# The 288-step complex recurrence of an S5 scan: products merged into one operation, pairs split into two halves

## The chip, the cores and the metric

The kernel runs on the 8 cores of one Trainium2 chip. Each core computes one batch element from start to end; nothing passes between the cores. The metric is the device time of the slowest core in microseconds (us), lower is better.

## The reference, cut to what matters

Two layers of a diffusion backbone run over 2048 latent tokens and 256 context tokens. Each layer has a mixer (a diagonal complex state space model S5, a gated convolution and a Conformer convolution) and a mixture of 16 SwiGLU experts. The change lies in the scan of S5:

```python
def linear_scan(lam_bar, bu):
    a = jnp.broadcast_to(lam_bar, (1,) + bu.shape[1:])
    _, h = lax.associative_scan(_linear_combine, (a, bu), axis=1)   # h[t] = lam_bar * h[t-1] + bu[t], complex
    return h
...
    for direction in range(2):
        ...
        h_c = linear_scan(lam_bar, bu_c)                 # context
        bu = bu.at[:, 0].add(lam_bar * h_c[:, -1])
        h = linear_scan(lam_bar, bu)                     # latent tokens
        y = y + jnp.real(jnp.einsum('bsgp,gnp->bsgn', h, c_mat)).reshape(bsz, seq, D_S5)
```

With 2 directions, 32 groups and 64 states there are 4096 complex states. They lie on 128 partitions in 32 columns, each a pair (real, imaginary), so that one state of the whole scan is a tile of 128x64 values.

## The kernel before, in words

A scan over 2304 tokens is cut into 288 chunks of 8 tokens (`NCH`). In each layer it takes three stages.

- **Pass 1** (`emit_B`, `emit_C`): TensorE projects, VectorE scans inside each chunk, and GpSimd writes the last value of each chunk into `XZ`, a bf16 table of 32 columns x 289 slots x 2.
- **The chain** (the loop `for k in range(NCH)` in `build_nc`, which the change touches): one state `z` is carried over the 288 chunks, `z <- lambda^8 * z + x[k]`, a complex multiplication by a constant and an addition. A step depends on the one ahead of it. `ZP[0]` and `ZP[1]` hold `z` in turns; `LRR` and `LII` hold the real and the imaginary part of the constant, each written twice so that it stands beside both members of a pair. The first operation makes `CA = z * LRR`, the second `CB = z * LII`, the third adds `x[k]` to `CA`, and the fourth and fifth make the new real part (`CA.re - CB.im`) and imaginary part (`CA.im + CB.re`). These five are VectorE's. GpSimd then copies the new state, as bf16, back to the slot of `XZ`.
- **Pass 2** (`gen_pair2` and the matmuls after it): TensorE multiplies the carried states by output matrices and VectorE adds the result to `YACC`. A barrier over all engines stands between chain and pass 2.

In layer 0 a barrier and a call of `emit_mod` stand between pass 1 and the chain. It multiplies the conditioning vector by the modulation weights of layer 1, loads these weights (25 MB) in two halves, and its last operation on GpSimd is an addition of 2x3072. The `MEMSET` of `ZP[0]`, on GpSimd, is queued behind that addition, and the chain's first operation waits for it.

The order on each engine is the order of the code. `Sched.op` appends an operation to its engine's list, with a wait on the counting semaphore of each engine that wrote or read one of its named keys last. The chain's keys are `ZP0r`, `ZP0i`, `ZP1r`, `ZP1i`, `CA` and `CB`. VectorE waits for its own results too (semaphore `c_dve`), unless a later count has been waited for already; only TensorE is left out of that. Engines run their lists in order: an instruction behind a waiting one waits too. Line 213 is the one line of the helper `TT` (tensor_tensor), line 238 that of `CP` (copy, cast) off ScalarE, 241 that of matmul, 251 that of memset, whoever calls them; all tiles of SBUF are called `arena`.

Of the kernel before, what the change touches and what calls it, by code (L numbers as in the profile page):

```python
# [11 lines left out]
ALU = mybir.AluOpType  # L12
# [132 lines left out]
def build_nc(dbg=False, stop=None):  # L145
# [29 lines left out]
    with ExitStack() as st:  # L175
# [10 lines left out]
        def alloc(cols, dt=F32, shape=None):  # L186
            c32 = cols if dt == F32 else (cols + 1) // 2
            c32 = (c32 + 7) // 8 * 8
            o = bump[0]
            bump[0] += c32  # L190
            assert bump[0] <= limit[0], (bump[0], limit[0])
            v = arena[:, o:o + c32]
            if dt != F32:
                v = v.bitcast(dt)
            v = v[:, 0:cols]
            return v

        def r3(v, b):
            return v.rearrange("p (a b) -> p a b", b=b)

        def r4(v, b, c):
            return v.rearrange("p (a b c) -> p a b c", b=b, c=c)
# [9 lines left out]
        def TT(eng, out_, a, b, op, reads, writes):  # L212
            S.op(eng, lambda e: e.tensor_tensor(out=out_, in0=a, in1=b, op=op), reads, writes)  # L213
# [20 lines left out]
        def CP(eng, out_, in_, reads, writes):  # L234
            if eng == 'act':
                S.op('act', lambda e: e.copy(out=out_, in_=in_), reads, writes)  # L236
            else:
                S.op(eng, lambda e: e.tensor_copy(out=out_, in_=in_), reads, writes)  # L238
# [11 lines left out]
        def MEMSET(eng, ap, val, writes):  # L250
            S.op(eng, lambda e: e.memset(ap, val), (), writes)  # L251
# [27 lines left out]
        for l in range(L):  # L279
# [162 lines left out]
            LRR = alloc(64); LII = alloc(64); LRR3 = r3(LRR, 2); LII3 = r3(LII, 2)  # L442
# [23 lines left out]
            XZ = alloc(32 * 289 * 2, BF16); XZ4 = r4(XZ, 289, 2)  # L466
# [182 lines left out]
                S.barrier()  # L649
                emit_mod(1, [UT.bitcast(F32)[:, 0:3072], CN[:, 0:3072]], MODSB1, BM1, 'L1')  # L650
            ZP = [alloc(64), alloc(64)]
            CA = alloc(64); CB = alloc(64)
            MEMSET('pool', ZP[0], 0.0, ['ZP0r', 'ZP0i'])
            CA3 = r3(CA, 2); CB3 = r3(CB, 2)
            CH_E = 'dve'
            for k in range(NCH):
                zp = ZP[k % 2]; zn = ZP[(k + 1) % 2]
                zpk = f'ZP{k % 2}'; znk = f'ZP{(k + 1) % 2}'
                zn3 = r3(zn, 2)
                xk = XZ4[:, :, k + 1, :]  # L660
                TT(CH_E, CA3, r3(zp, 2), LRR3, ALU.mult, [zpk + 'r', zpk + 'i', 'LRR'], ['CA'])
                TT(CH_E, CB3, r3(zp, 2), LII3, ALU.mult, [zpk + 'r', zpk + 'i', 'LII'], ['CB'])
                TT(CH_E, CA3, CA3, xk, ALU.add, ['CA', 'XZ'], ['CA'])
                TT(CH_E, zn3[:, :, 0], CA3[:, :, 0], CB3[:, :, 1], ALU.subtract, ['CA', 'CB'], [znk + 'r'])
                TT(CH_E, zn3[:, :, 1], CA3[:, :, 1], CB3[:, :, 0], ALU.add, ['CA', 'CB'], [znk + 'i'])
                CP('pool', xk, zn3, [znk + 'r', znk + 'i'], ['XZ' + str(k)])
            if stop == 'chain':
                break
            S.barrier()
# [454 lines left out]
```

How the kernel before makes its waits and increments, by code:

```python
                def body(engine, ops=ops):  # L136
                    for waits, fn, s, inc in ops:
                        for (ws, wv) in waits:
                            engine.wait_ge(self.sem[ws], wv)
                        if fn is not None:
                            fn(engine).then_inc(self.sem[s], inc)
```

## Time and profile before

| | |
|---|---|
| time, median of 2 runs | 7222.49 us (7172.33 to 7272.66) |
| the profiled execution's own time | 7108.54 us |
| its span on the slowest core (7) | 7107.0 us; the others from 7085.6 us on |
| VectorE busy | 51%, 8058 instructions |
| TensorE busy | 60%, 27716 matmuls |
| ScalarE, GpSimd busy | 18%, 23% |
| mean DMA rate | 48 GB/s |

The span is the time from a core's first instruction to its last. The profiled execution was 114 us below the median of the timed runs. Busy shares are means over stages that differ: pass 1 has TensorE and VectorE in turns, the chain has VectorE with GpSimd alone, the experts have TensorE ahead. The stage of the chain occurs twice, once in each layer.

### The profile page before, as it was taken

The numbers are of one execution on the slowest core, as the hardware profiler recorded it, in microseconds if no ns is written. First come the engines' busy times: TensorE is split into PE (matmuls) and PEld (weight loads), VectorE is DVE, ScalarE is ACT, GpSimd is POOL, SyncE is SP. The second block draws the span as 40 slices with busy tenths as digits, with TensorE's granted clock in tenths as the row PEclk, the third lists the DMA queues.
The fourth block names the chain that finished last, engine by engine and source line by source line (L and its number), as shares of the span: only waits on it lengthen the run. The fifth ranks groups of instructions, "written<-read, shape, count | busy, mean of one in ns | idle before, by whom it ended". The sixth has DMA issues, their size and how long they took to land.

```text
span 7107.0 us, 89099 instructions; the slowest of 8 cores (7085.6 to 7107.0 us)
## 1 busy us (share of the span) xinstructions
PE 4296.2 (60%) x27716; PEld 2707.5 (38%) x27716; DVE 3659.2 (51%) x8058; ACT 1260.3 (18%) x2090; POOL 1667.0 (23%) x1910
## 2 busy tenths in 40 slices
PE   4469997007464568888802599950446446888860
PEld 0268883007231333333301488850433214333320
DVE  0267772776334325555532477777734251555553
ACT  0323331000222220000012233320021212100001
POOL 0244441221201310000033344432211032110013
PEclk9678888559776579999955689875777766999985
DMA  7200004000203221111023000000021132111112
GB/s 188 85 7 1 1 2 143 1 1 8 89 7 104 93 71 54 54 54 48 19 89 101 12 1 1 2 1 1 2 69 33 45 110 77 66 60 54 54 45 74
DMA packets 180097, 341.88 MB, mean 48 GB/s; under 512 B 53984, under 2 KB 119776, under 8 KB 175328
## 3 DMA queue, kind: packets, MB, share of 16 engines
q1 hardware_dynamic: 134016, 236.98, 10.5%
q10 hardware_dynamic: 35584, 58.72, 2.5%
q0 software_dynamic: 10032, 40.47, 1.9%
q8 instruction: 231, 3.78, 0.2%
q14 instruction: 234, 1.92, 0.1%
HBM read 300.40 MB, written 45.19 MB: 49 GB/s over the span
## 4 chain that ended last, share of the span: by engine, by line
PE 47%; DVE 25%; issue 9%; DMA 6%; POOL 5%; ACT 4%; DVEq 1%; another core or an unknown queue 1%; SPq 1%; ACTq 0%; POOLq 0%
PE ps L241 43%; DVE arena L213 20%; PE ps L245 4%; POOL arena L213 4%; ACT arena L232 2%; DVE arena L248 2%; DMA arena<-xs 2%; DVE arena L222 2%; DMA arena<-w_mod 2%; ACT arena L236 1%; DVEq L139 1%; POOL arena L251 1%; DMA arena<-w_o 1%; DVE arena L492 1%
## 5 line engine op out<-in xcount | busy, mean ns | idle before, releaser
L241 PE MATMUL ps<-arena 128*128 128x64 bf16 (+6 forms) x25676 | 3876.8, 319 | 1627.9 <-DVE arena L213 1076.7
L241 PEld LDWEIGHTS ps<-arena 128*128 128x128 bf16 (+2 forms) x25676 | 2375.8, 116 | 3127.3 <-issue 2422.7
L213 DVE TENSOR_TENSOR arena<-arena,ps 128x512 f32<-128x512 f32 (+3 forms) x1956 | 1273.1, 667 | 1182.6 <-PE ps L241 1109.7
L213 DVE TENSOR_TENSOR arena<-arena 128x64 f32<-128x64 f32 (+4 forms) x4568 | 1262.2, 316 | 1089.5 <-DMA arena<-xs 289.2
L213 POOL TENSOR_TENSOR arena<-arena 128x1024 f32<-128x1024 f32 (+1 forms) x214 | 530.4, 2481 | 2081.5 <-DVE arena L213 1539.0
L245 PE MATMUL ps<-arena 128*128 128x128 f32 (+2 forms) x2040 | 434.3, 378 | 955.5 <-POOL arena L213 677.3
L238 POOL CAST arena<-arena 128x64 bf16<-128x64 f32 (+1 forms) x682 | 372.2, 546 | 2160.6 <-PE ps L241 1401.1
L238 POOL COPY arena<-arena 128x64 bf16<-128x64 bf16 (+3 forms) x738 | 562.5, 767 | 870.7 <-DVE arena L248 726.9
L248 DVE TENSOR_TENSOR_SCAN arena<-arena 128x512 bf16<-128x512 f32 (+1 forms) x640 | 678.4, 1121 | 152.2 <-ACT arena L236 151.9
L245 PEld LDWEIGHTS ps<-arena 128*128 128x128 f32 (+2 forms) x2040 | 341.3, 203 | 1044.4 <-issue 1043.5
L236 ACT COPY arena<-ps 128x512 f32<-128x512 f32 (+3 forms) x862 | 472.7, 551 | 1125.0 <-PE ps L241 978.5
L232 ACT ACTIVATE arena<-ps 128x512 f32<-128x512 f32 (+1 forms) x310 | 176.8, 570 | 1668.5 <-PE ps L241 1634.7
L236 ACT CAST arena<-ps 128x512 bf16<-128x512 f32 (+2 forms) x542 | 304.8, 563 | 803.0 <-PE ps L245 757.0
L232 ACT ACTIVATE arena<-arena 128x1024 f32<-128x1024 f32 (+8 forms) x221 | 160.3, 730 | 650.8 <-DVE arena L248 564.3
L222 DVE SCALAR_TENSOR_TENSOR arena<-arena 128x1024 f32<-128x1024 f32 (+4 forms) x182 | 150.6, 828 | 239.9 <-POOL arena L213 196.1
L236 ACT CAST arena<-arena 128x4096 bf16<-128x4096 f32 (+3 forms) x16 | 51.7, 3231 | 1171.0 <-DMA arena<-w_glu 500.2
L251 POOL MEMSET arena<- 128x1024 bf16 (+6 forms) x198 | 165.6, 864 | 270.6 <-PE ps L241 183.3
L213 DVE TENSOR_TENSOR arena<-ps,arena 128x512 f32<-128x512 f32 (+2 forms) x112 | 59.3, 529 | 305.3 <-PE ps L241 302.0
L217 DVE TENSOR_SCALAR arena<-arena 128x128 bf16<-128x128 f32 (+5 forms) x164 | 54.5, 332 | 305.6 <-DMA arena<-modv 270.3
L248 DVE BATCH_NORM_STATS2 arena<-arena 128x6 f32<-128x512 f32 x136 | 94.4, 694 | 14.4 <-DVE arena L248 0.5
L232 ACT ACT_TABLE_LOAD x39 | 50.0, 1283 | 268.4 <-DVE arena L213 92.8
L232 ACT ACTIVATE arena<-ps,arena 128x512 f32<-128x512 f32 (+1 forms) x100 | 64.4, 647 | 145.7 <-PE ps L241 143.4
(16 smaller groups left out, 159.6 us busy)
## 6 DMA issues: line engine op xcount, KB each, us to landing
arena<-xs SPq DMA_DIRECT2D x174, 512.0 KB, 3.4
arena<-w_gate SPq DMA_DIRECT2D x32, 1024.0 KB, 5.5
arena<-w_up ACTq DMA_DIRECT2D x32, 1024.0 KB, 5.5
arena<-w_down SPq DMA_DIRECT2D x32, 1024.0 KB, 6.9
xs<-arena POOLq DMA_DIRECT2D x52, 512.0 KB, 3.7
arena<-w_mod SPq DMA_DIRECT2D x16, 1536.0 KB, 7.0
arena<-w_mod ACTq DMA_DIRECT2D x16, 1536.0 KB, 6.8
arena<-modv SPq DMA_DIRECT2D x32, 512.0 KB, 7.8
```

Source lines behind the costliest of these rows:

```text
L139: engine.wait_ge(self.sem[ws], wv)
L213: S.op(eng, lambda e: e.tensor_tensor(out=out_, in0=a, in1=b, op=op), reads, writes)
L217: S.op(eng, lambda e: e.tensor_scalar(out=out_, in0=a, scalar1=s1, scalar2=None, op0=op0), reads, writes)
L222: S.op('dve', lambda e: e.scalar_tensor_tensor(out=out_, in0=a, scalar=sc, in1=b, op0=op0, op1=op1), reads, writes)
L232: S.op('act', lambda e: e.activation(out=out_, in_=in_, func=func, **kw), reads, writes)
L236: S.op('act', lambda e: e.copy(out=out_, in_=in_), reads, writes)
L238: S.op(eng, lambda e: e.tensor_copy(out=out_, in_=in_), reads, writes)
L241: S.op('pe', lambda e: e.matmul(out_, lhsT=lhsT, rhs=rhs, start=start, stop=stop), reads, writes)
L245: S.op('pe', lambda e: e.transpose(out=out_, in_=in_, identity=IDENT[0:n, 0:n]), list(reads) + ['IDENT'], writes)
L248: S.op(eng, lambda e: getattr(e, meth)(**kw), reads, writes)
L251: S.op(eng, lambda e: e.memset(ap, val), (), writes)
L492: S.op('dve', lambda e: e.scalar_tensor_tensor(out=out_im, in0=t1, scalar=-1.0, in1=t2, op0=ALU.mult, op1=ALU.subtract), ['T1', 'T2'], [ok ...
```

## The change

The two tables `LRR` and `LII` are copied side by side into one, `LL4`, so that for each column it holds (re, re, im, im). A broadcast view of `z` repeats each pair, and one multiplication of 16 columns x 2 x 2 = 64 values makes both products, into `CAB`. The 32 columns are worked as two halves of 16, with keys of their own (`ZP0h0r`, `CAB0` and so on): the loop over `h` stands inside a step, and it writes all four operations of the first half and then all four of the second. The copy to `XZ` still takes all 32 columns at once, after both halves.

```diff
-            CA = alloc(64); CB = alloc(64)
-            MEMSET('pool', ZP[0], 0.0, ['ZP0r', 'ZP0i'])
-            CA3 = r3(CA, 2); CB3 = r3(CB, 2)
+            CAB = alloc(128)
+            LL4 = alloc(128)
+            CAB4 = r4(CAB, 2, 2); LL4v = r4(LL4, 2, 2)
+            CP('pool', LL4v[:, :, 0, :], LRR3, ['LRR'], ['LL4'])
+            CP('pool', LL4v[:, :, 1, :], LII3, ['LII'], ['LL4'])
+            MEMSET('pool', ZP[0], 0.0, ['ZP0h0r', 'ZP0h0i', 'ZP0h1r', 'ZP0h1i'])
             CH_E = 'dve'
             for k in range(NCH):
                 zp = ZP[k % 2]; zn = ZP[(k + 1) % 2]
-                zpk = f'ZP{k % 2}'; znk = f'ZP{(k + 1) % 2}'
-                zn3 = r3(zn, 2)
-                xk = XZ4[:, :, k + 1, :]
-                TT(CH_E, CA3, r3(zp, 2), LRR3, ALU.mult, [zpk + 'r', zpk + 'i', 'LRR'], ['CA'])
-                TT(CH_E, CB3, r3(zp, 2), LII3, ALU.mult, [zpk + 'r', zpk + 'i', 'LII'], ['CB'])
-                TT(CH_E, CA3, CA3, xk, ALU.add, ['CA', 'XZ'], ['CA'])
-                TT(CH_E, zn3[:, :, 0], CA3[:, :, 0], CB3[:, :, 1], ALU.subtract, ['CA', 'CB'], [znk + 'r'])
-                TT(CH_E, zn3[:, :, 1], CA3[:, :, 1], CB3[:, :, 0], ALU.add, ['CA', 'CB'], [znk + 'i'])
-                CP('pool', xk, zn3, [znk + 'r', znk + 'i'], ['XZ' + str(k)])
+                zn3 = r3(zn, 2); zp3 = r3(zp, 2)
+                for h in range(2):
+                    us = slice(16 * h, 16 * h + 16)
+                    zpk = f'ZP{k % 2}h{h}'; znk = f'ZP{(k + 1) % 2}h{h}'
+                    ck = f'CAB{h}'
+                    xk = XZ4[:, us, k + 1, :]
+                    cab = CAB4[:, us]
+                    TT(CH_E, cab, zp3[:, us, :].unsqueeze(2).to_broadcast([128, 16, 2, 2]), LL4v[:, us], ALU.mult,
+                       [zpk + 'r', zpk + 'i', 'LL4'], [ck])
+                    TT(CH_E, cab[:, :, 0, :], cab[:, :, 0, :], xk, ALU.add, [ck, 'XZ'], [ck])
+                    TT(CH_E, zn3[:, us, 0], cab[:, :, 0, 0], cab[:, :, 1, 1], ALU.subtract, [ck], [znk + 'r'])
+                    TT(CH_E, zn3[:, us, 1], cab[:, :, 0, 1], cab[:, :, 1, 0], ALU.add, [ck], [znk + 'i'])
+                nk = f'ZP{(k + 1) % 2}'
+                CP('pool', XZ4[:, :, k + 1, :], zn3, [nk + 'h0r', nk + 'h0i', nk + 'h1r', nk + 'h1i'], ['XZ' + str(k)])
```

VectorE's queue in one step of the chain of layer 0, before: the two products, the addition of `x[k]`, the new real and the new imaginary part.

```order
L213 TENSOR_TENSOR arena<-arena 128x64 [waits c_dve]
L213 TENSOR_TENSOR arena<-arena 128x64
L213 TENSOR_TENSOR arena<-arena 128x64 [waits c_dve]
L213 TENSOR_TENSOR arena<-arena 128x32 [waits c_dve,c_pool]
L213 TENSOR_TENSOR arena<-arena 128x32
```

The same step now: merged product, addition, real part, imaginary part, first for one half and then for the other.

```order
L213 TENSOR_TENSOR arena<-arena 128x64
L213 TENSOR_TENSOR arena<-arena 128x16x2 [waits c_dve]
L213 TENSOR_TENSOR arena<-arena 128x16 [waits c_dve,c_pool]
L213 TENSOR_TENSOR arena<-arena 128x16
L213 TENSOR_TENSOR arena<-arena 128x64
L213 TENSOR_TENSOR arena<-arena 128x16x2 [waits c_dve]
L213 TENSOR_TENSOR arena<-arena 128x16 [waits c_dve]
L213 TENSOR_TENSOR arena<-arena 128x16
```

Five operations have become eight. The products no longer wait on VectorE's semaphore, and each half has two operations that do, each right behind the one that it waits for.

GpSimd's queue at the entry of the chain of layer 0, as a difference: the addition of 2x3072 is the last of `emit_mod`, the memset is that of `ZP[0]`, and the casts are the 288 copies of the chain.

```order
 L213 TENSOR_TENSOR arena<-arena 2x3072 [waits c_act,d_pool4]
+L238 COPY arena<-arena 128x32x2
+L238 COPY arena<-arena 128x32x2 [waits c_pool]
 L251 MEMSET arena 128x64
 L238 CAST arena<-arena 128x32x2 [waits c_dve] x288
```

The two copies that build `LL4` have come between the addition and the memset; the same two stand ahead of the memset in layer 1. TensorE's, ScalarE's and SyncE's queues are the same in both kernels.

## Rows read from the trace of the kernel before

**Rows 1.** The page's chain of work that ended last: shares by engine, by line

```profile
PE 47%; DVE 25%; issue 9%; DMA 6%; POOL 5%; ACT 4%; DVEq 1%; another core or an unknown queue 1%; SPq 1%; ACTq 0%; POOLq 0%
```

**Rows 2.** Windows: before, in and after both chains; busy us (instructions), granted clock, DMA

```profile
1118.80:1253.90 135.10, 88.62 (x192) 15.94 (x192) 0.00 (x0) 6.90 (x12) 14.42 (x5) 0.87 0.53 187
1253.90:1583.40 329.50, 0.00 (x0) 0.00 (x0) 245.26 (x1440) 0.00 (x0) 84.81 (x287) 0.50 0.00 1
1583.40:1700.00 116.60, 100.74 (x1888) 98.75 (x1888) 94.17 (x210) 0.00 (x0) 25.59 (x29) 0.94 0.01 2
4726.60:5056.10 329.50, 0.00 (x0) 0.00 (x0) 245.31 (x1441) 0.00 (x0) 84.83 (x287) 0.50 0.00 1
```

**Rows 3.** Timeline at the chains' entries: start, us, what [idle before <-releaser]

```profile
1247.08 6.64 POOL L213 TENSOR_TENSOR arena<-arena 2x3072 f32<-2x3072 f32 x1 [58.91 <-ACT arena L236]
1253.67 0.14 POOL L251 MEMSET arena<- 128x64 f32 x1
1253.91 2.67 DVE L213 TENSOR_TENSOR arena<-arena 128x64 f32<-128x64 f32 x13 [135.17 <-POOL arena L251]
...
4721.49 0.29 POOL L238 COPY arena<-arena 128x64 bf16<-128x64 bf16 x1
4721.73 0.15 POOL L251 MEMSET arena<- 128x64 f32 x1
4726.64 2.67 DVE L213 TENSOR_TENSOR arena<-arena 128x64 f32<-128x64 f32 x13
```

**Rows 4.** Timeline, VectorE, one instruction per row: second step of layer 0

```profile
1254.97 0.23 DVE L213 TENSOR_TENSOR arena<-arena 128x64 f32<-128x64 f32 x1
1255.11 0.26 DVE L213 TENSOR_TENSOR arena<-arena 128x64 f32<-128x64 f32 x1
1255.30 0.23 DVE L213 TENSOR_TENSOR arena<-arena 128x64 f32<-128x64 f32 x1
1255.63 0.19 DVE L213 TENSOR_TENSOR arena<-arena 128x32 f32<-128x32 f32 x1
```

**Rows 5.** The same, a later step and the start of the next

```profile
1307.65 0.23 DVE L213 TENSOR_TENSOR arena<-arena 128x64 f32<-128x64 f32 x1
1307.79 0.26 DVE L213 TENSOR_TENSOR arena<-arena 128x64 f32<-128x64 f32 x1
1307.98 0.23 DVE L213 TENSOR_TENSOR arena<-arena 128x64 f32<-128x64 f32 x1
1308.38 0.19 DVE L213 TENSOR_TENSOR arena<-arena 128x32 f32<-128x32 f32 x1 [0.17 <-DVE arena L213]
1308.49 0.19 DVE L213 TENSOR_TENSOR arena<-arena 128x32 f32<-128x32 f32 x1
1308.78 0.23 DVE L213 TENSOR_TENSOR arena<-arena 128x64 f32<-128x64 f32 x1
```

**Rows 6.** Groups by shape: busy us, mean ns of one | idle before (first three: chain of layer 0)

```profile
L213 DVE TENSOR_TENSOR arena<-arena 128x64 f32<-128x64 f32 x864 | 160.2, 235 | 167.6 <-POOL arena L251 135.2 <-DVE arena L213 2.2 <-issue 0.5
L213 DVE TENSOR_TENSOR arena<-arena 128x32 f32<-128x32 f32 x576 | 85.1, 190 | 51.7 <-DVE arena L213 51.1 <-issue 0.4
L238 POOL CAST arena<-arena 128x64 bf16<-128x64 f32 x287 | 84.8, 296 | 244.0 <-DVE arena L213 244.0
...
L213 DVE TENSOR_TENSOR arena<-arena 128x256 f32<-128x256 f32 x906 | 356.6, 429 | 225.9 <-ACT arena L236 156.0 <-POOL arena L251 9.8 <-PE ps L245 9.7
L213 DVE TENSOR_TENSOR arena<-arena 128x18 f32<-128x18 f32 x8 | 1.2, 176 | 0.4
```

**Rows 7.** Who waited for whom in the chain of layer 0: us, times, longest

```profile
DVE arena L213 <- DVE arena L213: 53.3, 293, 0.5
```

**Rows 8.** Timeline, GpSimd, two copies of the chain in layer 0

```profile
1300.92 0.30 POOL L238 CAST arena<-arena 128x64 bf16<-128x64 f32 x1 [0.83 <-DVE arena L213]
1302.05 0.29 POOL L238 CAST arena<-arena 128x64 bf16<-128x64 f32 x1 [0.83 <-DVE arena L213]
```

## The prediction

> **What bounds the kernel now.** I read the chain of waits first: TensorE holds 47% of it and VectorE 25% [rows 1]. Such shares mix stages, so the next view is busy time by window, around the stage that is edited [rows 2]. In both chain windows TensorE and ScalarE are at zero, there is no DMA to speak of, and GpSimd is busy for 85 us of 329.5, while VectorE runs 1440 instructions. The stage is VectorE's alone, and a barrier keeps pass 2 behind it. So every microsecond per step counts in full: 2 x 288 = 576 steps, 659 us in all, 9% of the span. 1% of the kernel is 0.125 us per step.
>
> The entry is another matter. In layer 0 VectorE has sat idle for 135 us when the chain begins, and GpSimd's memset releases it, behind the addition of 2x3072 [rows 3]. That wait is for the modulation weights, not for anything that is edited. In layer 1 GpSimd's memset is over at 4721.9 and VectorE starts the chain at 4726.6, so GpSimd has nearly 5 us in hand there [rows 3].
>
> Then the inside of a step, one instruction per row [rows 5]. The starts are 1307.65, .79, .98, 1308.38, .49 and 1308.78: intervals of 0.14, 0.19, 0.40, 0.11 and 0.29 us, 1.13 in all. VectorE overlaps neighbours that do not wait: the second product starts 0.14 behind a first that lasts 0.23, the imaginary part 0.11 behind a real part that lasts 0.19. One that waits for VectorE's semaphore starts 0.10 after the *end* of its source. The addition waits for the first product, 1307.65 + 0.23 + 0.10 = 1307.98; the next step's product waits for the imaginary part, 1308.49 + 0.19 + 0.10 = 1308.78. The real part waits for the addition (end 1308.21) and comes at 1308.38, 0.17 after it. It has a second wait, for GpSimd. In the second step of the chain, where there is no wait for GpSimd yet, it starts 1255.30 + 0.23 + 0.10 = 1255.63 [rows 4], though GpSimd had the whole of its copy to do. So 0.07 is what the second wait costs, although GpSimd's copy of two steps ago is long done: a copy lasts 0.30 us and comes once per 1.13 us [rows 8].
>
> So a step is not the sum of five durations but a path with three exposed results. It is this path that I rebuild.
>
> **The change, part by part.**
>
> *Durations of the new shapes.* The merged product has 64 values, as the old one: 0.23 us. The addition has 32, a shape that takes 0.19. The real and imaginary parts have 16. The nearest row is 128x18 with 176 ns; 32 values take 190 and 256 take 429 [rows 6], a slope of 1.07 ns per value, so 0.17 us. The interval between neighbours without a wait is 0.14 for 64 values and 0.11 for 32; by the same slope it is 0.09 behind one of 16.
>
> *The first half of a step.* Product to addition, a waiting pair: 0.23 + 0.10 = 0.33. Addition to real part: 0.19 + 0.10, and 0.07 for the wait on GpSimd, which this one has: 0.36. Real to imaginary part, no wait: 0.09. Imaginary part to the second half's product: its operands were written a step ago, it has no wait, so 0.09. Sum 0.87.
>
> *The second half.* The same without the wait on GpSimd: 0.33 + 0.29 + 0.09 + 0.09 = 0.80. The last term is the start of the next step's product, which reads the first half, finished four operations earlier; there the merged split does win, 0.09 in place of 0.29.
>
> *The step.* 0.87 + 0.80 = 1.67 us for 1.13, so +0.54. Term by term: the exposed result at the step's end goes (-0.20). The two others now occur twice: from the first product to the addition +0.33, from the addition to the real part 0.36 + 0.29 for 0.40, +0.25. Real to imaginary part is two starts for one, +0.07, and the second half's product has a start of its own, +0.09. Before, the second product stood in the first hole; now nothing stands there, because the two halves are queued one behind the other and VectorE takes its queue in order. Nothing of the second half can run while the first waits. 576 x 0.54 = +311 us.
>
> *Around the steps.* A chain takes 329.45 us, and 288 x 1.127 is 324.6; the other 4.9 us are longer gaps now and then, up to 0.5 us [rows 2, 7]. They come in equal distances in the queue, so I let them grow with the instructions, 8 for 5: +2.9 per chain, +6 in all.
>
> *The two copies that build the table.* In layer 0 they stand between the addition that releases and the memset, on the path. Each is about a copy of 0.30 us [rows 8], and the second waits for the first: +1 us. In layer 1 they lie in the 5 us that GpSimd has in hand: nothing. If pass 1 ended earlier on VectorE, they would cost the same 1 us.
>
> *GpSimd's copy per step.* It waits for the second half's imaginary part and lasts 0.30 us in a step of 1.67: hidden. It is waited for two steps later. While it runs, a neighbour on VectorE is stretched: the second product takes 0.26 us beside it and the first 0.23 [rows 5]. Before, nothing waited for that second product at once. Now the copy may fall on the first half's addition, which the real part waits for. The bounds are 0 and +0.04 us per step, +23 us; I take 0, as the other products and additions show 0.23 with or without it, and keep 0.04 for the range.
>
> *The new views.* A product with a repeated pair is not in the trace at this size. At 256 values, where `cplx_outer` reads broadcast views of both operands, the mean is 429 ns, and it lies on the line through the plain ones [rows 6]. So I take no cost. The upper bound is twice the time per value on the product, 64 x 1.07 = 0.07 us, twice per step, +79 us. Neither view can be quicker than a plain one, so below it is nothing.
>
> *What is behind the chain.* TensorE's granted clock is 0.50 in the chain, its lower level, and 0.94 in pass 2 [rows 2]. It has fallen before the chain ends already, and a longer idle time finds it at the same level: nothing.
>
> **The sum.** 311 + 6 + 1 = +318 us. Made against the profiled execution that is 7108.5 + 318 = 7427 us. That execution lies 114 us under the median of the timed runs, 7222.5, and the edit adds a fixed number of microseconds, so the forecast is 7222.5 + 318 = 7540 us, +4.4%.
>
> **The rivals.**
>
> *Operations cost their durations, waits cost nothing.* By this one neighbours run one after another and the semaphore is free. For: the five mean durations of a step, 3 x 0.235 + 2 x 0.190 = 1.085, come near the measured 1.127. Against: the starts 0.11 and 0.14 behind instructions of 0.19 and 0.23 [rows 5]. It would give 2 x 0.235 + 2 x 0.190 + 4 x 0.174 = 1.546, +0.46 per step, 266 + 7 = +273 us: 7495 us. The Trainium skill has such a rule ("VectorE: DVE Perf Modes", section "The DRAIN you can't avoid"): a chain of VectorE operations costs by their number, and the semaphore between them nothing. This trace does not agree, with a start 0.10 us behind the end of an operation that is waited for, and 0.08 ahead of the end of one that is not.
>
> *The halves hide each other's latency; not slower.* If a result were there soon enough that the four waits cost nothing, the step would be its eight starts: 2 x 0.14 + 2 x 0.11 + 4 x 0.09 = 0.86, and 0.07 for GpSimd, 0.93 for 1.13. That is -0.20 x 576 = -115, +7, so 7114 us, -1.5%. For: the keys of the halves are apart, and the product of a step no longer waits. Against: each waiting operation stands directly behind its source in the queue, and the rows give that pair 0.10 us beyond the duration. It decides when the four waits together cost under 0.20 us per step beyond the starts; by the rows they cost 0.74 (twice 0.33 - 0.14, twice 0.29 - 0.11).
>
> *The new views and GpSimd's copy are dear.* Both upper bounds, 79 + 23, on top of the sum: +420, 7642 us. For: nothing in the trace has quite this view. Against: the broadcast operands at 256 values.
>
> **How the numbers follow.** 0.75 for the forecast, 0.12 for durations that add up (7495), 0.08 for the dear views (7642), 0.05 for the hidden latency (7114). The range goes down to 7420, which holds the sum against the profiled execution (7427) and the count of durations; above it goes to 7645 and takes in the third rival. Only the hidden latency and errors of another kind lie outside. Slower by over 2% (about what a measurement of this kernel can tell from no change) begins at +144 us, or +0.25 us per step: three of the four cases lie well beyond. I give slower 0.94, within 2% 0.05, faster 0.01.
>
> **What the profile of the changed kernel would show.** VectorE alone in both chain windows, each about 329.5 + 158 = 488 us long with 2304 instructions. One instruction per row: addition 0.33 behind its product, real part 0.36 (first half) and 0.29 (second) behind its addition, imaginary part and following product at 0.09. By the rival of durations, products would start 0.17 behind the imaginary part; hidden latency would show additions at 0.14 behind their products. A dear view would show a product longer than 0.23. All other stages as before, to a microsecond or two. I would be wrong if the interval behind 16 values is not 0.09 but has a floor, say 0.11, which it has four times per step: +46 us, still in the range; or if the waiting pair costs something else with smaller shapes.

## The result and the profile after

The changed kernel takes 7461.3 us (median of 11 runs) against 7124.2 us (10 runs) of the kernel before on the same chip: ratio 1.0467, 95% interval 1.0437 to 1.0498. It is slower. The ratio leaves out the executions in which the cores of one die ran slower, here those of 7564.8 and 7621.1 us (the kernel before has such executions too). The profiled execution took 7446.7 us, 338.2 more than that of before (7108.5), and that difference can be placed.

The windows around the two chains, columns as in [rows 2]:

```profile
1118.80:1258.80 140.00, 94.11 (x224) 19.56 (x221) 1.38 (x2) 6.91 (x12) 14.84 (x7) 0.86 0.51 181
1258.80:1757.60 498.80, 0.00 (x0) 0.00 (x0) 352.96 (x2304) 0.00 (x0) 69.17 (x287) 0.50 0.00 1
1757.60:1874.20 116.60, 99.58 (x1888) 97.58 (x1888) 94.83 (x212) 0.00 (x0) 25.59 (x29) 0.95 0.01 2
4894.90:5393.80 498.90, 0.00 (x0) 0.00 (x0) 353.04 (x2305) 0.00 (x0) 69.17 (x287) 0.50 0.00 1
```

Each chain is 498.8 us for 329.5 [rows 2], with 2304 instructions of VectorE for 1440. Twice 169.3 is 338.6 us, and that is the difference. The other stages moved by a few microseconds that cancel: the first chain starts 4.9 us later (4.4 of it are there before the new copies begin), and the stretch between the chains is 5.9 us shorter. That much is scatter between cores: in the profiled execution of the kernel before, the first chain starts between 1248.8 and 1255.8 us, while its length is 330.9 to 331.3 us on every core up to pass 2 (500.3 to 500.6 in the changed kernel). Pass 2 behind the chain has the same 1888 matmuls in 116.6 us at nearly the same granted clock (0.95 for 0.94).

The entry of the chain in layer 0 (timeline of GpSimd and VectorE, columns as in [rows 3]):

```profile
1251.43 6.64 POOL L213 TENSOR_TENSOR arena<-arena 2x3072 f32<-2x3072 f32 x1 [57.88 <-ACT arena L236]
1258.02 0.60 POOL L238 COPY arena<-arena 128x64 f32<-128x64 f32 x2
1258.56 0.15 POOL L251 MEMSET arena<- 128x64 f32 x1
```

The two new copies take 0.60 us together, on the path. The inside of a step, one instruction per row as in [rows 5]:

```profile
1311.11 0.19 DVE L213 TENSOR_TENSOR arena<-arena 128x32 f32<-128x32 f32 x1
1311.48 0.19 DVE L213 TENSOR_TENSOR arena<-arena 128x16 f32<-128x16 f32 x1 [0.17 <-DVE arena L213]
...
1311.68 0.22 DVE L213 TENSOR_TENSOR arena<-arena 128x64 f32<-128x64 f32 x1
1312.00 0.19 DVE L213 TENSOR_TENSOR arena<-arena 128x32 f32<-128x32 f32 x1
1312.29 0.19 DVE L213 TENSOR_TENSOR arena<-arena 128x16 f32<-128x16 f32 x1
...
1312.49 0.22 DVE L213 TENSOR_TENSOR arena<-arena 128x64 f32<-128x64 f32 x1
1312.81 0.19 DVE L213 TENSOR_TENSOR arena<-arena 128x32 f32<-128x32 f32 x1
1313.18 0.18 DVE L213 TENSOR_TENSOR arena<-arena 128x16 f32<-128x16 f32 x1 [0.17 <-DVE arena L213]
```

Read from one real part with the wait on GpSimd to the next: 1311.48 to 1313.18, 1.70 us. Product to addition is 0.32; addition to real part 0.37 with the wait on GpSimd and 0.29 without; the two operations of 16 values and the start of the next product take 0.20 together. Two groups by shape in the chain of layer 0:

```profile
L213 DVE TENSOR_TENSOR arena<-arena 128x16 f32<-128x16 f32 x1150 | 162.7, 183 | 83.3 <-DVE arena L213 52.9 <-issue 0.8
L213 DVE TENSOR_TENSOR arena<-arena 128x64 f32<-128x64 f32 x576 | 126.1, 219 | 136.3 <-POOL arena L251 135.6
```

Busy time rose by 108 us per chain and the span of the chain by 169: most of the rest is VectorE between a source and the operation that waits for it, in gaps too short for the timeline to mark.

### The profile page after: what moved, and what is told of

Read it like the earlier page. It is cut to its first block, busy times and chain, and to the rows that moved or that the text cites. A ratio compares the mean times of both kernels' runs of the same rounds, so it can differ in the third digit from the quotient of the medians.

```text
span 7445.2 us, 91411 instructions; the slowest of 8 cores (7423.1 to 7445.2 us)
## 1 busy us (share of the span) xinstructions
PE 4306.3 (58%) x27716; PEld 2711.0 (36%) x27716; DVE 3873.1 (52%) x9786; ACT 1262.1 (17%) x2090; POOL 1639.5 (22%) x1914
## 4 chain that ended last, share of the span: by engine, by line
PE 45%; DVE 27%; issue 10%; DMA 6%; POOL 5%; ACT 4%; DVEq 1%; another core or an unknown queue 1%; SPq 0%; ACTq 0%; POOLq 0%
PE ps L241 41%; DVE arena L213 22%; PE ps L245 4%; POOL arena L213 4%; ACT arena L232 2%; DVE arena L248 2%; DMA arena<-xs 2%; DVE arena L222 2%; DMA arena<-w_mod 1%; DVEq L139 1%; ACT arena L236 1%; DMA arena<-w_o 1%; POOL arena L251 1%; DVE arena L492 1%
## 5 line engine op out<-in xcount | busy, mean ns | idle before, releaser
L213 DVE TENSOR_TENSOR arena<-arena 128x16 f32<-128x16 f32 (+6 forms) x6296 | 1475.6, 272 | 1215.8 <-DMA arena<-xs 289.9
L238 POOL CAST arena<-arena 128x64 bf16<-128x64 f32 (+1 forms) x682 | 340.8, 500 | 2530.6 <-PE ps L241 1394.5
```

## The experiments

The theory is the prediction's: a step is a path of exposed results in an in-order queue. The rival is that operations cost their durations, wherever they stand. The length given for each is that of the chain of layer 0 in the profile, from its first operation (the negation, where a kernel has one) to VectorE's first operation of pass 2: 331.3 us before (1253.91 to 1585.21), 500.6 in the changed kernel. It takes in the 1.8 to 2.2 us between the chain's last operation and pass 2. Ratios are against the kernel before, on the same chip.

**One product, no halves** (`merge_only`).

```diff
-                TT(CH_E, CA3, r3(zp, 2), LRR3, ALU.mult, ...)
-                TT(CH_E, CB3, r3(zp, 2), LII3, ALU.mult, ...)
+                TT(CH_E, CAB4, zp3.unsqueeze(2).to_broadcast([128, 32, 2, 2]), LL4v, ALU.mult, ...)
```

> The merged product over all 32 columns, no halves: 4 operations per step in place of 5. Theory (a path of exposed results: a waiting operation starts 0.10 us behind the end of its source, 0.17 with the wait on GpSimd, one without a wait at the interval of its predecessor): product of 128 values 0.29 + 0.10, addition of 64 values 0.23 + 0.17, real to imaginary part 0.11, imaginary part to next product 0.19 + 0.10: 1.19 us per step against 1.13, about +35 us against the kernel before (ratio 1.005). Rival (operations cost their durations): 0.29 + 0.235 + 2 x 0.19 = 0.905 against 1.085, about -104 us (ratio 0.985).

Measured: ratio 1.0068 (1.0022 to 1.0113), chain 364.4 us, step 1.24 us.

```profile
1304.22 0.21 DVE L213 TENSOR_TENSOR arena<-arena 128x32 f32<-128x32 f32 x1 [0.17 <-DVE arena L213]
1304.35 0.21 DVE L213 TENSOR_TENSOR arena<-arena 128x32 f32<-128x32 f32 x1
1304.66 0.29 DVE L213 TENSOR_TENSOR arena<-arena 128x128 f32<-128x128 f32 x1
1305.06 0.23 DVE L213 TENSOR_TENSOR arena<-arena 128x64 f32<-128x64 f32 x1
1305.46 0.21 DVE L213 TENSOR_TENSOR arena<-arena 128x32 f32<-128x32 f32 x1 [0.17 <-DVE arena L213]
```

One operation fewer per step and yet slower. The path is as reckoned (0.40, 0.40), save the last two operations: they last 0.21 and start 0.13 apart, where the same 32 values took 0.19 and 0.11 before [rows 5]. They now read every fourth value of `CAB` instead of every second of `CA`. That is 0.04 to 0.05 us of the step. The rival's gain of 104 us is out.

**Two halves, products apart** (`split_only`): the loop over `h` as in the changed kernel, with the two old products in it.

> The two halves one behind the other, but the two products apart as before: 10 operations per step. Theory: first product to addition 0.19 + 0.10 with the second product inside it, addition to real part 0.19 + 0.17 or + 0.10, then 0.11 and 0.09: 0.85 + 0.78 = 1.63 us per step, less than the 1.70 of the changed kernel though it has two operations more; about +300 us against the kernel before (ratio 1.042). Rival (durations add up): 6 x 0.19 + 4 x 0.18 = 1.87, more than the changed kernel, about +455 us (ratio 1.064).

Measured: chain 474.6 us, 26 less than the changed kernel, with ten operations per step for eight; the copies of GpSimd come 1.61 us apart. The ratio is 1.034 (1.021 to 1.048), from few runs.

```profile
1305.42 0.24 POOL L238 CAST arena<-arena 128x64 bf16<-128x64 f32 x1 [1.37 <-DVE arena L213]
1307.04 0.24 POOL L238 CAST arena<-arena 128x64 bf16<-128x64 f32 x1 [1.37 <-DVE arena L213]
```

So the halves alone are worth +143 us per chain, and the merge on top of them another 26, which is 0.09 us per step. Its parts can be read one instruction at a time: the merged product exposes 0.32 us up to the addition where the first of two products exposed 0.29, twice (0.07), and the starts behind the operations of 16 values are 0.10 and 0.10 apart where they were 0.09 and 0.09 here (0.04); the first addition, which GpSimd's copy stretches to 0.21 here, is back at 0.19 (-0.02). The loss lies in the split, and within the split in the order, as the next run shows.

**The same eight operations, halves in turns** (`interleaved`; the edit in words).

```diff
-                for h in range(2):
-                    product(h); addition(h); real part(h); imaginary part(h)
+                for h in range(2): product(h)
+                for h in range(2): addition(h)
+                for h in range(2): real part(h); imaginary part(h)
```

> The changed kernel's eight operations, same shapes, with the halves taken in turns: product, product, addition, addition, real and imaginary part of the first half, then of the second. Theory: while one half waits the other's operation runs; the path of one half is 0.32 + 0.36 + 0.11 + 0.28 = 1.07 and the step about 1.08 us, 0.05 less than before and 0.62 less than in the changed kernel: about -27 us against the kernel before (ratio 0.996). Rival (number and durations of operations decide): no change against the changed kernel, +338 us (ratio 1.047). A third possibility, that four waits that are nearly met still cost some 0.07 each as the one for GpSimd does: 1.20 to 1.35 us per step, +40 to +130 us.

Measured: ratio 0.9991 (0.994 to 1.0043), chain 334.0 us: 166.6 less than in the changed kernel, by the order of the code alone (the waits follow from the order). Shapes and count are the same. The gain of 27 us over the kernel before that was expected did not come.

```profile
1305.45 0.22 DVE L213 TENSOR_TENSOR arena<-arena 128x64 f32<-128x64 f32 x1
1305.63 0.23 DVE L213 TENSOR_TENSOR arena<-arena 128x64 f32<-128x64 f32 x1
1305.77 0.22 DVE L213 TENSOR_TENSOR arena<-arena 128x32 f32<-128x32 f32 x1
1305.96 0.19 DVE L213 TENSOR_TENSOR arena<-arena 128x32 f32<-128x32 f32 x1
1306.17 0.19 DVE L213 TENSOR_TENSOR arena<-arena 128x16 f32<-128x16 f32 x1
...
1306.56 0.22 DVE L213 TENSOR_TENSOR arena<-arena 128x64 f32<-128x64 f32 x1
```

The second half's operations stand in the holes of the first. The step is 1.12 us, not 1.08. The second product starts 0.18 to 0.19 behind the first and not 0.14, because its own source, the last imaginary part, has only just ended: it too starts 0.10 behind that. It doesn't delay the first half. The first half's addition lasts 0.22 instead of 0.19, beside GpSimd's copy (0.30 us from 1305.66), and it is waited for: the real part starts 0.17 behind its end (1305.77 + 0.22 + 0.17 = 1306.17, with rounding). That is the 0.03 us for which the prediction kept 0.04. Steps alone make 322 us, where they made 324.6 before; about 10 us are longer gaps now and then, 4.9 before, and 2 lie between the chain and pass 2.

**Real and imaginary parts apart in memory** (`planar`): `CAB`, `ZP` and `LL4` hold 16 real values and then 16 imaginary ones, everything else as in the changed kernel.

> The changed kernel with real and imaginary parts apart (16 values side by side) in the state, the product and the table, so that the four operations of 16 values read and write neighbours; the addition of x now hops at every value instead. It asks why the imaginary part starts 0.11 us behind the real part and not 0.09. If the stride does it: 0.09, durations 0.17 instead of 0.18, and the step is 0.04 to 0.06 us shorter (1.65), about -30 us against the changed kernel, unless the addition's hops give it back. If it is a floor behind an instruction that has waited: 0.11 stays and the step is 1.70 or a little more.

Measured: ratio 1.047 (1.037 to 1.058), chain 500.1 us for 500.6.

```profile
1302.92 0.17 DVE L213 TENSOR_TENSOR arena<-arena 128x16 f32<-128x16 f32 x1 [0.17 <-DVE arena L213]
1303.10 0.22 DVE L213 TENSOR_TENSOR arena<-arena 128x64 f32<-128x64 f32 x1
1303.42 0.22 DVE L213 TENSOR_TENSOR arena<-arena 128x32 f32<-128x32 f32 x1
1303.74 0.18 DVE L213 TENSOR_TENSOR arena<-arena 128x16 f32<-128x16 f32 x1
```

Real part to next product is 0.18 instead of 0.20, twice 0.09: the stride made the difference, there is no floor. `split_only` says which stride: there the operations of 16 values read every second value of `CA` and `CB`, last 0.18 and 0.17 us and also start 0.09 apart. It is the fourfold stride of `CAB`, which the merge brings, that costs 0.01 us each time. But the addition now reads single values of `XZ` and lasts 0.21 or 0.22 instead of 0.19, and its real part comes 0.32 behind it. Each won 0.02 is given back.

**One copy in eight steps** (`ring8`): the old five operations, with the state in 16 slots in turns.

```diff
-                CP('pool', xk, zn3, ...)
+                if k % 8 == 7:
+                    CP('pool', XZ4[:, :, k - 6:k + 2, :], ZR4[:, s0:s0 + 8].rearrange("p s u c -> p u s c"), ...)
```

> The five operations of the kernel before, but the states go to 16 slots in turns and GpSimd copies eight steps at once, so that VectorE waits for GpSimd in one step of eight. Theory (the second wait of the real part costs 0.07 us though it is long met): seven steps of eight take 1.06 instead of 1.13, chains of about 311 us instead of 329.5, -36 us (ratio 0.995). Rival (the 0.07 is the neighbour GpSimd, which shares memory, or belongs to the addition): no change, since GpSimd moves the same values.

Measured: ratio 0.9985 (0.9946 to 1.0025), chain 326.0 us. Steps without the wait do take 1.06 us; but eight steps take 8.90 and not 8.55. One operation in forty is long. GpSimd's copies:

```profile
1303.43 0.67 POOL L238 CAST arena<-arena 128x512 bf16<-128x512 f32 x1 [8.51 <-DVE arena L213]
...
1312.33 0.68 POOL L238 CAST arena<-arena 128x512 bf16<-128x512 f32 x1 [8.23 <-DVE arena L213]
```

The timeline of VectorE there, two products merged in one row (the first lasts 0.23):

```profile
1303.40 0.78 DVE L213 TENSOR_TENSOR arena<-arena 128x64 f32<-128x64 f32 x2
```

The second product starts inside GpSimd's copy, at 1303.55, and ends at 1304.18, 0.08 behind the end of the copy (1304.10); elsewhere it lasts 0.22. The gain was mostly hidden by a stall that I had not thought of: 13 us of the 18 per chain that seven shorter steps in eight are worth.

**Real and imaginary part by one addition** (`signed`): `LIS` holds (im, -im), and the pair is read in reverse.

```diff
-                TT(CH_E, zn3[:, :, 0], CA3[:, :, 0], CB3[:, :, 1], ALU.subtract, ...)
-                TT(CH_E, zn3[:, :, 1], CA3[:, :, 1], CB3[:, :, 0], ALU.add, ...)
+                TT(CH_E, zn3, CA3, CB3[:, :, ::-1], ALU.add, ...)
```

> The constant's imaginary part is kept as (im, -im), and real and imaginary part are made by one addition that reads the second product with each pair reversed: 4 operations per step, all of 64 values. Theory: first product to addition 0.33, addition to new state 0.40, new state to next product 0.23 + 0.10 = 0.33: 1.06 us per step for 1.13, about -40 us (ratio 0.994). Rival (operations cost their durations): 4 x 0.235 = 0.94 for 1.085, -83 us (ratio 0.988). If the reversed pair is dear, no gain or a loss.

Measured: ratio 0.9951 (0.9913 to 0.999), chain 310.2 us; GpSimd's copies mostly come 1.06 us apart. The path holds and the reversed pair costs nothing: the rows of the new state show 0.23.

**The copy on ScalarE**, which is idle in the chain (`before_act`, `ring8_act`): `CP('act', ...)` for `CP('pool', ...)`, first in the kernel before and then in the one with 16 slots.

> The kernel before with the copy of each step on ScalarE, idle in the chain, instead of GpSimd. Theory (the 0.07 us ahead of the real part is the price of a second wait, whichever engine it names; GpSimd's copy stretches only an operation that nothing waits for at once): the second product takes 0.22 instead of 0.26 us, the real part still comes 0.17 behind the addition, the step stays 1.13 and the time stays (ratio 1.000). Rival (GpSimd's presence makes the 0.07): step 1.06, -40 us (ratio 0.994).

> The kernel with 16 state slots and one copy per eight steps, the copy on ScalarE. With GpSimd's copy an operation of VectorE that started inside it lasted 0.65 us instead of 0.22 and ended right behind it. Theory (VectorE's two-operand operation can't run beside GpSimd's copy, and ScalarE's doesn't disturb it): no long operation, eight steps in 8.55 us instead of 8.90, chains of about 314 us to the first operation of pass 2 instead of 326 (before 331.3): about -33 us against the kernel before (ratio 0.995). Rival (the stall is the write of 512 values itself or the ring's addresses): it stays, time as ring8.

Measured for the first: ratio 1.0009 (0.9969 to 1.005), chain 331.2 us.

```profile
1308.11 0.22 DVE L213 TENSOR_TENSOR arena<-arena 128x64 f32<-128x64 f32 x1
1308.30 0.23 DVE L213 TENSOR_TENSOR arena<-arena 128x64 f32<-128x64 f32 x1
1308.70 0.19 DVE L213 TENSOR_TENSOR arena<-arena 128x32 f32<-128x32 f32 x1 [0.17 <-DVE arena L213]
```

The second product is back at 0.22 us, and the real part still comes 0.17 behind the addition. So the 0.07 is the price of a second wait (in `ring8`, seven real parts of eight have one wait and start 0.10 behind their addition), and GpSimd's part was the stretch alone. For the second: ratio 0.9968 (0.9925 to 1.001), chain 313.7 us, 12.3 less than with GpSimd's copy, and no long operation:

```profile
1308.46 0.63 ACT L236 CAST arena<-arena 128x512 bf16<-128x512 f32 x1 [8.18 <-DVE arena L213]
1316.99 0.64 ACT L236 CAST arena<-arena 128x512 bf16<-128x512 f32 x1 [7.90 <-DVE arena L213]
```

Eight steps take 8.53 us, though the copy is as long as GpSimd's. It was GpSimd that held VectorE up, not the write nor the addresses of the slots.

**All that helped, together** (`best`, `best_act`): merged product, halves in turns, signed constant, 16 slots; six operations per step. The copy on GpSimd, then on ScalarE.

> Merged product, halves in turns, signed constant (6 operations per step: product, product, addition, addition, state, state) and GpSimd's copy once in eight steps. Theory: one half's path is 0.32 + 0.29 + 0.29 = 0.90 us, the six starts are 0.69, so the step is 0.90 to 0.92 for 1.13: chains of about 265 us instead of 329.5, -125 us (ratio 0.982). If durations add up: 2 x 0.22 + 4 x 0.19 = 1.20, +40 us.

> The kernel with six interleaved operations per step and one copy per eight steps, the copy on ScalarE. Theory: the step stays 0.92, the operation of 0.56 us once in eight steps goes back to 0.19: about 0.35 us per eight steps less, 36 x 0.35 = 13 us per chain, 279 us instead of 292, about -100 to -105 us against the kernel before (ratio 0.985 to 0.986). Rival: no change against the version with GpSimd's copy.

Measured: 0.9866 (0.9819 to 0.9914), chain 291.9 us; and 0.989 (0.981 to 0.997), chain 278.7 us. Chain by chain the second is the shortest of all, 52.6 us under the kernel before, twice; timing can't tell the two apart. The stall of `ring8` is in the first:

```profile
1306.42 0.67 POOL L238 CAST arena<-arena 128x512 bf16<-128x512 f32 x1 [7.15 <-DVE arena L213]
1306.58 0.56 DVE L213 TENSOR_TENSOR arena<-arena 128x32 f32<-128x32 f32 x1
```

The first lies 27 us over its expectation of 265, although the step is 0.92 us as expected: 13 us are this stall, about 10 the longer gaps and 2 the way to pass 2, and the expectation had none of the three. The second lies where its expectation had it (279), but that was reckoned from the first's measured chain less the stall, so it confirms the stall and not the path. The path agrees with it: 288 x 0.92 is 266, and 10 and 2 on top are 278. Both versions beat the kernel before, by 1.3% and 1.1%. Whether the merge and the halves pay in them was not run by itself: with the signed constant and the slots alone a step would be three times 0.33, 0.99 us, an estimate from the rows of `signed` and `ring8`, so the halves in turns would be worth 0.07 us per step, less some longer gaps.

## Why the prediction was right

**The bound and the scale.** Right: the chains account for the whole difference, 338.6 us against 338.2, and the rest moved only by what scatters. Against the same chip's median of 7124 the edit is +4.7%, where +318 us on 7222 was forecast as +4.4%. That the absolute time came out 79 us under the forecast is the base's doing: the median shown of the kernel before was 98 us above the one from ten runs. The time alone would not have settled much: the range of 7420 to 7645 also held the rivals at 7495 and 7642. What settles it is the difference of 338 us against 318, 273 and 420, and the rows.

**Exposed results.** Right, and by the runs not only argued: order alone gives back 166.6 us of 169.3 per chain (`interleaved`). 0.10 us behind a source and 0.17 with a second wait hold in every kernel that ran, wherever the queue let the waiting operation start.

**The sizes.** The step is 1.70 for 1.67. The first half came out at 0.32 + 0.37 + 0.20 = 0.89 (forecast 0.87) and the second at 0.32 + 0.29 + 0.20 = 0.81 (0.80). The mis-sized terms are those of the operations of 16 values. Real to imaginary part is 0.103 us and imaginary part to the next product 0.096, both forecast as 0.09, and the operations last 183 ns on the mean, not the 174 reckoned from the nearest row. Addition to real part is 0.007 us longer than forecast, each time. The product to the addition is 0.321 for 0.33, which gives a third of it back. Together the step is 1.705 us and grew by 0.578 us instead of 0.54, and 0.038 us in 576 steps is 22 us, all of what the sum was short. It was named as a danger, as a floor; it is the fourfold stride (`planar` and `split_only`: 0.17 to 0.18 us, and starts 0.09 apart).

**Around the steps.** Longer gaps grew from 4.9 to nearly 8 us per chain, as forecast by the count of instructions (+2.9). That the rule held may be luck: the eight operations of `interleaved` have about 10 us of them. The two copies cost 0.6 us for 1.

**GpSimd's copy.** I took 0 of 0 to 0.04. In the changed kernel the copy runs beside the second half's addition (0.24 us from 1311.01; the addition starts at 1311.11 and lasts 0.19). The addition ends 0.06 behind the copy as it is, so it is not stretched and the copy costs nothing; in `interleaved`, where the copy ends later in the addition, it costs 0.03 us per step, near the upper bound. The 0 was the better guess, but for a reason that the prediction did not give.

**The new views.** The repeated pair costs nothing: 0.22 us. The prediction's ground for it was thin, since the row of 256 values that lies on the line is one of the two through which the line was drawn. What costs is the fourfold stride behind it, 0.02 us per operation at 32 values (`merge_only`) and 0.01 at 16, which the bound did not have in view.

**The rivals.** Durations that add up are out by `merge_only` (slower with fewer operations) and `split_only` (faster than the changed kernel with more), and most plainly by `interleaved`. The rule of the Trainium skill that a chain costs by the number of its operations and the semaphore nothing extra ("VectorE: DVE Perf Modes", "The DRAIN you can't avoid") does not hold here: 4, 5, 8 and 10 operations gave 1.24, 1.13, 1.70 and 1.61 us, and the same 8 gave 1.12. That page rests it on eight copies that took 13.88 us; no run here has a chain of operations that long. Hidden latency did not occur in the changed kernel; in `interleaved` it occurs, for the most part. The dear views are out by the product of 0.22 us.

**Open.** The longer gaps come more often where the queue has more entries, waits counted (about 14 steps apart before, 10 in the changed kernel, 16 in `merge_only`, 9 in `interleaved`); I have not tested what they are.

## What to carry to other kernels

In a serial chain on one in-order engine, write down each operation's source and what stands between the two; the cost is that path, not the number of operations. Splitting the work gives something to fill the holes with, but only if it is queued in them: one half behind the other doubles the holes. Before a copy on another engine is made larger, look in the trace whether an operation that starts beside it is stretched; if so, try the copy on another idle engine. And when operations are merged, look at the strides with which the next ones read the result.

## What the runs showed of the hardware

- An operation of VectorE with two operands in SBUF that starts inside a copy of GpSimd ends 0.04 to 0.08 us behind that copy, if it would have ended earlier: 0.26 us for 0.22 beside one of 0.30, 0.64 for 0.22 (`ring8`) and 0.56 for 0.19 (`best`) beside one of 0.67. A copy of the same 128x512 on ScalarE (0.63) leaves it at 0.22.
- It seems to go the other way too: GpSimd's copy of 128x64 lasts 0.24 us where it starts late in an operation of VectorE or at its end (`split_only`, the changed kernel), 0.30 where it starts 0.03 us into a product of 64 values (the kernel before) and 0.36 as early in one of 128 (`merge_only`). The cause of that was not tested.
- A second wait that has long been met costs 0.07 us in front of a VectorE operation, whether it names GpSimd or ScalarE.
- A fourfold stride in such small operations counts: 32 values with every fourth read last 0.21 us and let the next start after 0.13, with every second 0.19 and 0.11. A twofold one does not: 16 values with every second read (`split_only`) last 0.17 to 0.18 us, as neighbours do (`planar`). A pair read in reverse costs nothing (`signed`: 0.23 us for 64 values, as the plain addition).
